# Embedding product only in the tail, weights laid out by partition, tiles normed in place, 3x384 groups

### What is the reference?

```python
a = rmsnorm(h, g_mix)
q, k, v, r, alow, u, vg = split_cols(a @ w_in, sizes)
log_a = log_sigmoid(alow @ w_a2 + b_a) / 16
o, s_new = gla_recurrence(q * 128**-0.5, k, v, log_a, s0)   # S_t = diag(e^log_a) S + k^T v
o = rmsnorm(o, g_gla_norm) * silu(r)
vn = layernorm(gelu(vg), g_gmlp_ln, b_gmlp_ln)
m = rmsnorm(gelu(u) * (W_s vn + b_s), g_gmlp_out)           # W_s: 8 lower triangles 128x128
h = h + concat([o, m]) @ w_out
f = rmsnorm(h, g_ffn)
gate, up = split_cols(f @ w_ffn_in)
h = h + (silu(gate) * up) @ w_ffn_out
pe = rmsnorm(p_l @ w_ple, g_ple)                            # p_l: 256 wide
h = h + pe * sigmoid(rmsnorm(h, g_pg) @ w_pg)
y = rmsnorm(h, g_final)
```

### Which lines change?

- The product with w_ple and its sums of squares run only in the tail, tile by tile (`pe`), beside the gate and the mix (`gate`, `mix`, `final`).
- The host lays the weights, the states and p out so that one partition's data are contiguous; w_k and w_q come in four parts, and w_a2 and b_a in one array.
- The first four tiles have four buffers (two lie in ring buffer 3); the gain g_mix reaches all partitions by a matmul with a row of ones.
- The own tiles are normed and transposed in the place where they end (`aT`), without `xw`.
- The state product runs inside the loop of U, one step behind; U has 4 slots in place of 16.
- The decay of the sample tile has buffers of its own, and the multiplication by the layer norm's gain goes to GpSimd for six tiles.
- The feed-forward's groups are 384, 384 and 384 tokens; its last two blocks are two passes in place of one.

```diff
-        def prev_norm_gen():
-            prev = None
-            for n_, t in enumerate([4, 5, 6, 7, 0, 1, 2, 3]):
-                x_, Bx_ = xload(xp, t)
...
-                if n_ == 3:
-                    W["k"] = win(0, C_K, "k", [Bx_])
-                if n_ == 7:
-                    W["v"] = [win(1, C_V, "v0", [Bx_]), win(2, C_V + 512, "v1", [Bx_])]
...
+        for c in range(4):
+            S.dma("act", grow[32 * c:32 * c + 1, :], g_mix[c * 512:(c + 1) * 512].unsqueeze(0), writes=[Bgrow[c]], boost=5000.0 - c)
+        px = []
+        for n_ in range(4):
+            px.append(xload(xp, porder[n_], 4))
+            if n_ == 1:
+                S.dma("sp", wa2b, w_a2b, writes=Bwa2)
+        Wk, BWk = win_ch(0, w_k, "k", [[px[2][1]], [px[2][1]], [px[3][1]], [px[3][1]]])
+        bg_ = [nextpf() for _ in range(4)]
+        MM([(bg_[c][0][:], onerow[32 * c:32 * c + 1, :], grow[32 * c:32 * c + 1, :], True, True) for c in range(4)],
+           [Bonerow] + Bgrow, [x[1] for x in bg_], 2.0)
+        for c in range(4):
+            DCOPY(gmix[:, c * 512:(c + 1) * 512], bg_[c][0][:], [bg_[c][1]], [Bgmix[c]], 512)
...
-        run_streams(ple_gen(), prev_norm_gen())
-        Wk, BWk = W["k"]
-        Wv = W["v"]
-        prev_group(1)
-        prev_group(0)
...
+        for n_ in range(4):
+            prev_norm(n_)
+        for n_ in range(4, 8):
+            px.append(xload(xp, porder[n_], 4))
+        d1 = prev_decay(1)
+        for n_ in range(4, 8):
+            prev_norm(n_)
+        prev_k(1, *d1)
+        d0 = prev_decay(0)
+        prev_k(0, *d0)
+        Wv = [win(1, T_V, "v0", [px[7][1]]), win(2, T_V + 1, "v1", [px[7][1]])]
...
+            def s_part(d):
+                MM([(sb_[h // 2][0][:, (h % 2) * 256:(h % 2 + 1) * 256], UT[:, d % 4, h * 128:(h + 1) * 128],
+                     Wv[h // 2][0][:, d, (h % 2) * 256:(h % 2 + 1) * 256], d == 0 and h % 2 == 0, d == 15 and h % 2 == 1)
+                    for h in range(4)], [BUT[d % 4], Wv[0][1], Wv[1][1]], [sb_[0][1], sb_[1][1]], c_mm(4, 256))
...
-                S.dma("sp", s0f[s3], st0[i].rearrange("h k v -> k h v"), writes=[Bs0f[s3]])
+                S.dma("sp", s0f[s3], st0[i], writes=[Bs0f[s3]])
...
-        groups = [(0, 4), (4, 8), (8, 9)]
+        groups = [(0, 3), (3, 6), (6, 9)]
...
+        Wpg = [ring_load(2, w_pg[0], "pg0"), ring_load(1, w_pg[1], "pg1")]
+        for t in range(NT):
+            ffn2([NFB - 2], t)
...
-            ffn2([NFB - 2, NFB - 1], t)
+            ffn2([NFB - 1], t)
             g_norm1(t)
...
+        def pe(t):
+            p_, Bp_ = pT[t % 2], BpT[t % 2]
+            s_, Bs_ = pst[t % 2], Bpst[t % 2]
+            S.dma("pool", p_, pmT[t], writes=[Bp_])
+            bks = []
+            for db in range(4):
+                pk, Bpk = nextpf()
+                held.add(Bpk)
+                bks.append((pk, Bpk))
+                dense(pk[:], lambda k: p_[:, k, :], lambda k: wple[:, k, db * 512:(db + 1) * 512], 2, [Bp_, Bwple], [Bpk], 512)
+                j = zcn[0] % 2
+                zcn[0] += 1
+                ACT(z[j], pk[:], AF.Square, [Bpk], [Bz[j], Bs_], 512, scale=float(D) ** -0.5, accum_out=s_[:, db:db + 1])
...
+            RSTD(s_[:, 5:6], s_[:, 4:5], [Bs_], [Bs_])
+            pes[t] = bks
...
+        for t in range(2, NT):
+            pe(t)
+            for db in range(4):
+                gate(t, db)
+                mix(t, db)
+            final(t)
```

More of the change, by code:

```diff
@@ L21 @@
 EPS = 1e-6
-C_Q, C_K, C_V, C_R, C_A, C_U, C_VG = 0, 512, 1024, 2048, 3072, 3088, 4112
+T_V, T_R, T_U, T_VG = 0, 2, 4, 6
 REORDER = True
 SLACK = 1.0
+TABLE = 0.0
+SAMPLE_BOOST = 0.0
 LAT = 0.3
-DMA_RATE = 3.3e5
+DMA_RATE = 3.9e5
 def _snap(fn, depth=0):
@@ L65, with __init__ @@
 class Op:
-    __slots__ = ("kind", "e", "fn", "reads", "writes", "kb", "cost", "prev", "nb")
-    def __init__(self, kind, e, fn, reads, writes, kb, cost, prev, nb):
+    __slots__ = ("kind", "e", "fn", "reads", "writes", "kb", "cost", "prev", "nb", "boost")
+    def __init__(self, kind, e, fn, reads, writes, kb, cost, prev, nb, boost):
+        self.boost = boost
         self.kind, self.e, self.fn, self.reads, self.writes = kind, e, fn, reads, writes
@@ L86, in __init__ @@
         self.space = []
+        self.bst = 0.0
     def buf(self, name, rng=None):
@@ L109, in _touch, with op @@
         return prev
-    def op(self, e, fn, reads=(), writes=(), cost=None):
+    def op(self, e, fn, reads=(), writes=(), cost=None, boost=0.0):
         if cost is None:
@@ L114, in op, with dma @@
         prev = self._touch(list(reads) + list(writes))
-        self.pend.append(Op("op", e, _snap(fn), list(reads), list(writes), None, float(cost), prev, 0))
-    def dma(self, e, out, in_, reads=(), writes=(), key=None, after=()):
+        self.pend.append(Op("op", e, _snap(fn), list(reads), list(writes), None, float(cost), prev, 0, boost + self.bst))
+    def dma(self, e, out, in_, reads=(), writes=(), key=None, after=(), boost=0.0):
         kb = key if key is not None else (writes[0] if writes else reads[0])
@@ L122, in dma @@
         prev = self._touch(list(reads) + list(writes)) + [b for b in after]
-        self.pend.append(Op("dma", e, (out, in_), list(reads), list(writes), kb, 2.0, prev, nb))
+        self.pend.append(Op("dma", e, (out, in_), list(reads), list(writes), kb, 2.0, prev, nb, boost + self.bst))
     def _wait(self, e, deps):
@@ L258, in _order @@
             if o.kind == "dma":
[L259 to L262, removed]
+                efree[o.e] = bt + (1.1 if o.e == "pool" else 0.42)
+                if o.nb < 7e4:
+                    fin[i] = bt + o.cost + o.nb / DMA_RATE
+                me, ot = ("dma_sw", "dma_hw") if o.e == "pool" else ("dma_hw", "dma_sw")
+                t0 = max(bt, efree.get(me, 0.0))
+                full = o.nb / DMA_RATE
+                both = max(0.0, efree.get(ot, 0.0) - t0)
+                d0 = t0 + (2 * full if both >= 2 * full else full + both / 2)
+                if both > 0:
+                    efree[ot] = efree[ot] + min(both / 2, full)
+                efree[me] = d0
+                if o.nb >= 7e4:
+                    fin[i] = d0 + o.cost
             else:
@@ L361, in build_nc @@
     xp = din("xp", [NPREV * 128, D])
-    pmT = din("pmT", [256, NTOK])
-    st0 = din("st0", [16, 4, 128, 256])
+    pmT = din("pmT", [NT, 128, 2, 128])
+    st0 = din("st0", [16, 128, 4, 256])
     g_mix = din("g_mix", [D])
-    w_in = din("w_in", [D, 5136])
-    w_a2 = din("w_a2", [16, 512])
-    b_a = din("b_a", [1, 512])
+    w_k = din("w_k", [4, 128, 16, 128])
+    w_q = din("w_q", [4, 128, 16, 128])
+    w_tok = din("w_tok", [8, 128, 16, 512])
+    w_al = din("w_al", [128, 16, 16])
+    w_a2b = din("w_a2b", [128, 128])
     g_gla = din("g_gla", [1024])
@@ L438, in ACT @@
             S.op("act", lambda: nc.scalar.activation(out=out, in_=in_, func=func, **kw), reads=reads, writes=writes,
-                 cost=c_act(n, ptr) + (0.09 if "accum_out" in kw else 0.0))
+                 cost=c_act(n, ptr) + (0.17 if "accum_out" in kw else 0.0))
         def ACOPY(out, in_, reads, writes, n):
@@ L465, in TS, with RSTD @@
                      reads=reads, writes=writes, cost=c_dve(n, rate))
-        def RECIP(out, in_, reads, writes):
-            S.op("dve", lambda: nc.vector.reciprocal(out=out, in_=in_), reads=reads, writes=writes, cost=0.17)
+        def RSTD(out, in_, reads, writes):
+            S.op("act", lambda: nc.scalar.activation(out=out, in_=in_, func=AF.Sqrt, bias=EPS, scale=1.0), reads=reads, writes=writes,
+                 cost=0.2 + TABLE)
+            S.op("dve", lambda: nc.vector.reciprocal(out=out, in_=out), reads=writes, writes=writes, cost=0.17)
         def MM(jobs, reads, writes, cost):
@@ L501, in ring_load, with win, win_ch @@
             return t, b
-        def win(i, c0, tag, after=()):
-            return ring_load(i, w_in_v[:, :, c0:c0 + 512], tag, after)
+        def win(i, c, tag, after=()):
+            return ring_load(i, w_tok[c], tag, after)
+        def win_ch(i, src, tag, after=((), (), (), ())):
+            lo = ring_tile[i][1]
+            Region.tid += 1
+            t4 = ring_tile[i][0].rearrange("p k n -> p (k n)").rearrange("p (c k n) -> p c k n", c=4, k=16)
+            bs = S.bufs(4, "w_%s_" % tag, [(Region.tid, lo + 4096 * c, lo + 4096 * (c + 1)) for c in range(4)])
+            for c in range(4):
+                S.dma("pool", t4[:, c, :, :], src[c], writes=[bs[c]], key=chkey[i][c], after=after[c])
+            return t4, bs
         def bcast(gt, Bg, vec):
             S.dma("sp", gt, vec.partition_broadcast(128), writes=[Bg])
[L510 to L526, removed]
         ident, r_ = MI.T([128, 128], BF16)
         Bid = S.buf("ident", r_)
-        rpe, r_ = MI.T([128, NT], F32)
-        Brpe = S.buf("rpe", r_)
         m_keep = MI.mark()
@@ L553, in dset @@
             S.op("dve", lambda: nc.vector.memset(ap, v), writes=[B], cost=cost)
+        m1 = RING[1].mark()
```

(168 more changed lines are left out.)

227 lines of the change are left out of this document (94 added, 133 removed).

### What did one profiled run look like?

One profiled execution on the slowest core, in us unless ns is written; L12 is line 12 of the kernel. 1 busy time (PEld: TensorE's weight loads), 2 busy tenths in 40 slices (PEclk: granted clock), 3 DMA queues, 4 the chain that ended last, 5 costly groups with the idle time before them and its releaser, 6 DMA issues.

```text
span 1923.8 us, 26729 instructions; the slowest of 8 cores (1912.2 to 1923.8 us)
## 1 busy us (share of the span) xinstructions
PE 1813.3 (94%) x10188; PEld 901.1 (47%) x10188; DVE 771.6 (40%) x1200; ACT 490.0 (25%) x857; POOL 142.6 (7%) x120
## 2 busy tenths in 40 slices
PE   4797988989998999999999999999999999999996
PEld 1345444444444455454545454545454544455442
DVE  3454451453176253124233332424241515146567
ACT  5655332464273033000000000000000000024355
POOL 1001021222000000000000000000000000000000
PEclk9898989999999999999999999999999999999998
DMA  8955268427559277755657473838282828442814
GB/s 178 194 146 121 63 129 190 83 41 99 105 110 182 61 76 120 78 54 78 59 73 70 63 74 58 85 48 88 44 88 45 88 44 88 60 63 55 116 50 153
DMA packets 166148, 174.19 MB, mean 91 GB/s; under 512 B 7492, under 2 KB 152456, under 8 KB 162184
## 3 DMA queue, kind: packets, MB, share of 16 engines
q0 software_dynamic: 140112, 110.58, 47.1%
q1 hardware_dynamic: 25912, 61.92, 10.1%
HBM read 264.19 MB, written 18.87 MB: 147 GB/s over the span
## 4 chain that ended last, share of the span: by engine, by line
PE 82%; DMA 5%; DVE 5%; ACT 4%; issue 3%; DVEq 0%; ACTq 0%; POOLq 0%; SPq 0%
PE pf L473 81%; ACT arena L438 3%; DMA arena<-w_in 3%; DVE arena L456 2%; PE pb L483 1%; DVE arena L448 1%; DMA arena<-xp 1%; DMA sso<-arena 1%; ACT L438 1%; DMA arena<-st 1%; DVE arena L722 0%; ACT arena L442 0%; DVE arena L445 0%; DVE arena L464 0%; DVE arena L468 0%
## 5 line engine op out<-in xcount | busy, mean ns | idle before, releaser
L473 PE MATMUL pf<-arena 128*128 128x512 bf16 (+2 forms) x9416 | 1771.3, 352 | 77.2 <-DMA arena<-w_ple 21.3
L473 PEld LDWEIGHTS pf<-arena 128*128 128x128 bf16 x9416 | 853.3, 99 | 973.9 <-issue 119.2
L448 DVE TENSOR_TENSOR arena<-pf,arena 128x512 f32<-128x512 f32 (+2 forms) x605 | 396.0, 659 | 821.6 <-PE pf L473 746.0
L438 ACT ACTIVATE arena<-pf 128x512 bf16<-128x512 f32 (+4 forms) x310 | 159.2, 526 | 1010.7 <-PE pf L473 958.9
L438 ACT ACTIVATE arena<-arena 128x2048 bf16<-128x2048 f32 (+9 forms) x203 | 157.9, 787 | 180.0 <-DVE arena L448 99.9
L180 POOL DMA_DIRECT2D arena<-w_f x55 | 58.6, 1067 | 989.9 <-PE pf L473 932.1
L448 DVE TENSOR_TENSOR arena<-arena 128x512 f32<-128x512 f32 (+6 forms) x145 | 108.9, 760 | 42.7 <-DMA arena<-g_ln 11.6
L456 DVE SCALAR_TENSOR_TENSOR arena<-arena 128x2048 bf16<-128x2048 f32 (+3 forms) x67 | 118.7, 1775 | 16.4 <-DMA arena<-g_mix 7.8
L456 DVE SCALAR_TENSOR_TENSOR arena<-pf,arena 128x128 f32<-128x128 f32 (+4 forms) x152 | 68.4, 485 | 65.1 <-PE pf L473 57.5
L442 ACT COPY arena<-pb 128x1024 bf16<-128x1024 bf16 (+1 forms) x62 | 61.8, 999 | 102.9 <-PE pb L483 102.8
L438 ACT ACT_TABLE_LOAD x55 | 70.6, 1283 | 25.1 <-PE pf L473 11.9
(11 more groups left out here) (22 smaller groups left out, 78.7 us busy)
## 6 DMA issues: line engine op xcount, KB each, us to landing
arena<-w_f POOLq DMA_DIRECT2D x44, 1024.0 KB, 19.6
arena<-w_f POOLq DMA_DIRECT2D x11, 2048.0 KB, 17.1
arena<-w_in POOLq DMA_DIRECT2D x10, 2048.0 KB, 26.1
arena<-xm SPq DMA_DIRECT2D x18, 1024.0 KB, 8.9
y<-arena SPq DMA_DIRECT2D x18, 512.0 KB, 2.6
arena<-xp SPq DMA_DIRECT2D x8, 1024.0 KB, 8.9
arena<-st SPq DMA_DIRECT2D x16, 512.0 KB, 5.7
sso<-arena SPq DMA_DIRECT2D x16, 512.0 KB, 5.0
```

The costliest lines, as they stand in the source:

```text
L438: S.op("act", lambda: nc.scalar.activation(out=out, in_=in_, func=func, **kw), reads=reads, writes=writes, cost=c_act(n, ptr) + (0.09 if " ...
L448: S.op("dve", lambda: nc.vector.tensor_tensor(out=out, in0=a, in1=b, op=op), reads=reads, writes=writes, cost=c_dve(n, rate))
L473: ins = nc.tensor.matmul(o, lhsT=l, rhs=r, start=st, stop=sp_)
```

### What were the times without the change?

| what | us |
|---|---|
| median of 3 runs (1922.91 to 1973.26) | 1923.35 |
| profiled execution, its own time | 1925.14 |
| its span on the slowest core | 1923.8 |
| TensorE busy (94%) | 1813.3 |
| VectorE busy (40%) | 771.6 |
| ScalarE busy (25%) | 490.0 |
| casting (software) DMA queue, 140112 packets, 110.58 MB | 47.1% of 16 engines |

### What happened to the run time?

The edit hardly moved the run time (+0.21%).

The changed kernel takes 1927.86 us (median of 16 runs) beside 1924.96 us of the kernel before: ratio 1.0021, 95% interval 1.0012 to 1.0030. It did not become faster; the forecast was 1845 us. In some executions cores ran at a lower granted clock (down to 0.81) and took 10 to 350 us longer, so the times in us from here on are those of the others: a median of 1927.6 us for the changed kernel (13 executions), and of 1923.3 to 1924.2 us for the kernel before in three series.

What follows compares the result with a forecast made beforehand. TensorE was taken to set the end in feed-forward and tail, with the start close to transfer-bound. 1923 - 55 - 16 - 8 + 5 = 1849 us, and state loads made it 1845, between 1810 and 1882.

Steps and rivals of the forecast that it cites:

- 55 from the start: Start: early product dropped, long weight runs and more buffers let weights be requested earlier; 55 us back, though still near transfer-bound.
- 16 from the regrouped feed-forward: Feed-forward: three 384-wide groups cut a block from 93.4 to 91.9 us, about 16 us over 11 blocks.
- 3 from the tail: Tail: about 8 us back from less trailing vector work, against perhaps 5 us lost on norms.
- the rest from the states: State loads in long runs: a little more gain, taking the sum from 1849 to 1845 us.
- only one tile's mix trails: Tail: some 16 us of vector work trail TensorE; working by tile leaves one tile's mix, about 8 us back.
- norms that the last feed-forward pass hides less well: Tail: the last block's narrower passes, 3.4 us of products a tile, hide the norms less; perhaps 5 us lost.
- its rival: Whole kernel: start returns only 10 us, 384-wide groups nothing, tail's ScalarE alternation costs 10 us; about 1920 us; within 2%: 0.08.
- the price of a narrow product: Feed-forward: 512-wide products at 0.213 us leave 8.3 us for 128 narrow ones, 65 ns each instead of 53.
- 23 MB at 182 GB/s: Start: some 23 MB must still arrive through full queues, about 125 us where the old stage took about 182.

### Why the prediction of 1845 us was wrong

The forecast was a gain of 78 us: 55 from the start, 16 from the regrouped feed-forward, 3 from the tail, the rest from the states. What came was 17 us from the start with its state loads, nothing from the feed-forward, and a tail 18 us longer. So the start is the largest part of the error, some 42 us (59 with the states were forecast), and the tail with 21 us the one that turned the sign. The main cause of the unchanged time is the new tail: with the old tail put back the changed kernel took 1908.4 us in place of 1927.6, and that tail ran in 289 us where the new one needs 307. That run made no sums of squares of the embedding product, which the kernel before made in its start; without them the kernel before took some 7 us less, so an estimate for a whole kernel with the new start and the old tail is the sum of the two, 1915 us; no run shows it.

**The tail, forecast 3 us shorter.** The forecast took 8 us off because by tile "only one tile's mix trails" the last product, and put 5 us against it for norms that the last feed-forward pass hides less well. The step that failed is that the tail was priced by what trails the last product alone, and not by what the new order asks of ScalarE and of the weight buffers.
- ScalarE now alternates between root and sigmoid in every tile. The changed kernel's timeline of ScalarE (start, length):

```profile
1834.97 1.28 ACT L476 ACT_TABLE_LOAD   x1 [0.34 <-DVE arena L1423]
1836.27 0.20 ACT L476 ACTIVATE arena<-arena 128x1 f32<-128x1 f32 x1
1836.49 1.28 ACT L445 ACT_TABLE_LOAD   x1
1837.78 0.60 ACT L445 ACTIVATE arena<-pf 128x512 f32<-128x512 f32 x1
```

  A root of 0.20 us costs two table loads of 1.28 us each. From 1778 us on there are 34 of them, 43.6 us. With the roots left out the kernel took 1920.3 us, 7.3 us less: TensorE's three gaps behind 1778 us closed (waits for VectorE of 3.6 us on every one of the eight cores, none without the roots), and the trail behind its last product shrank from 15.2 to 12.2 us. The prediction had named this mechanism, only as its rival and at 10 us. The Trainium skill, "ScalarE: Activation LUTs", section "What ACT_TABLE_LOAD costs", gives about 1283 ns for the load, and the trace agrees; its further drain of 1380 ns does not show in these rows, where the next instruction begins 0.02 us after the load.
- The gate's last weight block takes a buffer that the last feed-forward block uses to its end. The load is issued at 1753.1 us and its users run at 1776.3; the first tiles now want this block almost at once, while the old tail ran two column blocks over all nine tiles first. TensorE was busy for 16.6 of 25 us in that stretch, and stood 8.4 us, 5.2 of them for this load. Behind the wait its granted clock was at the lower of the two levels, 1.2 GHz, for 5 us in which it ran 12 products in place of 23, another 2.4 us (length, busy time and instructions of TensorE, of its weight loads, VectorE, ScalarE and GpSimd, clock, DMA share, GB/s):

```profile
1776.30:1781.30 5.00, 4.96 (x12) 1.75 (x13) 3.39 (x6) 0.72 (x2) 0.00 (x0) 0.50 0.11 23
1781.30:1786.30 5.00, 5.00 (x24) 2.25 (x23) 3.32 (x7) 2.46 (x4) 0.00 (x0) 0.99 0.01 2
```

  Without that load the kernel took 1920.2 us, 7.4 us less.
- These two make 14.7 of 19.2 us if they add, which no run tried together; without the roots the wait for the weight block was 5.5 to 7.4 us on the eight cores, where it had been 3.7 to 6.3, so they are not independent. Of the rest, the trace shows 3.5 us in the last pass over the feed-forward (TensorE 45.5 of 49 us between 1704 and 1753 us), where the old tail on the changed kernel waited 0.4 us; it is the narrower pass that the prediction priced at 5 us, and no run isolates it.
- The trail that was to shrink by 8 us shrank by 1.5, from 16.7 to 15.2 us. The tail of the kernel before took its last two column blocks tile by tile already, so its trail was one or two tiles' work too, and there was little to gain.

**The feed-forward, forecast 16 us shorter.** The step that failed is the price of a narrow product. From 94 instructions in a 20 us window the forecast took 0.213 us for 512 columns and gave all that was left of the block to the 128-column ones, 65 ns each. A window cuts products at both edges, so its count is too high by about one (20 / 0.2158 = 92.7). By the spacing of the weight loads a 512-column product takes 0.2158 us and a 384-column one 0.1625 us, and with these the 128-column ones of the kernel before come out at 56 ns ((93.48 - 400 x 0.2158) / 128). At the full granted clock of this stretch, 2.4 GHz, each of the three is its columns and 2.5 ns more. A block has 528 products and the same columns in either division, so nothing could change: 93.48 us a block after, 93.42 before, and with the old groups put back alone the kernel took 1926.8 us. The Trainium skill, "TensorE: Matmul & The Clock Gate", section "Wait — 56ns, not 53.3ns?", states this fixed cost of about 2.5 ns a matmul; the trace agrees.

**The start, forecast 55 us shorter.** The direction was right, the size was not. The forecast said that the stage would still be bound by transfers, and let it end with its bytes: 23 MB at 182 GB/s, 125 us where the old stage took 182. The bytes were not the error: the changed kernel moved 24.4 MB in its first 125 us, and up to 219 GB/s in the window where 182 had been taken for full queues. The step that failed is that the stage ends when its bytes are there.
- In the changed kernel the state U^T W_v of the other half is ready at 148.2 us. From 108.8 to 144.8 us TensorE runs 188 products without a gap, and before that the chain waits 18.6 us for one tile of the other half and 17.3 us for an own tile. While the first of these came, from 33.8 us on, the DMA engines were busy throughout (share 1.00): weights and tiles are requested together, and an earlier tile lands in 13.5 us in place of 8.9.
- The old stage had not taken 182 us for this either: its state was ready at 155.9 us. What ended at 178 us was a wait of 22.1 us for the query weights (the forecast read them as the value weights), requested at 156.0 us, when the buffer of U came free. The changed kernel requests them from 48.9 us on, and this wait is gone from its chain. (The forecast also gave the earlier tiles four times the buffers; they went from two to four.)

The transfer waits on the chain of the first 200 us went from 72.7 to 54.0 us, 18.7 us less, and the feed-forward's first load is issued 16.6 us earlier (648.3 for 664.9). Over the whole stretch TensorE's idle time did not fall at all (93.8 us before, 96.2 after); its busy time fell by 19.4 us, about the size of the removed early embedding product, which had taken 22.3 us. Still the product is not the whole of the lead: taken out of the old kernel alone it returned some 7 us (two executions), for it had run between 21 and 56 us, while the chain waited for transfers. The new layouts alone returned nothing (1924.9 beside 1924.2 us). The other 10 us or so come from the rest of the new start or from the parts together; that was not taken apart, and the cause of this part stays open.

### What carries over to other kernels?

A lead at the start is worth only what the end of the program leaves of it: read the time between fixed points of the program, stage by stage, in both traces. Before an order "by tile" is chosen for a tail, count the function-table changes that it asks of ScalarE in each tile, and when each weight buffer comes free against its first use. Before a stage is priced by its bytes, look in the trace for what ends it, and which tensor each wait is for. Fewer and longer DMA packets, and a regrouping that keeps the number of products and their columns, gained nothing here.

### What was not expected of the hardware?

Packets of the casting queue fell to about a ninth (140112 to 14928) and its share of the DMA engines from 47.1% to 33.3%, without any change in the time. A load of ScalarE's tables takes 1.28 us, with 0.01 to 0.02 us behind it before the next instruction. A product costs 2.5 ns over its columns at 128, 384 and 512 columns alike (56, 162.5 and 215.8 ns). After a wait of 5.2 us TensorE ran for 5 us at half its clock.
